# First loads of two stages moved into the stage before, and attention keys stored by blocks of 128 rows

**Profiler page.** One profiled execution on the slowest core, in us unless ns is written; L12 is line 12 of the kernel. 1 busy time (PEld: TensorE's weight loads), 2 busy tenths in 40 slices (PEclk: granted clock), 3 DMA queues, 4 the chain that ended last, 5 costly groups with the idle time before them and its releaser, 6 DMA issues. The chain is left out here.

```text
span 2768.5 us, 47024 instructions
## 1 busy us (share of the span) xinstructions
PE 2564.0 (93%) x15072; PEld 2354.0 (85%) x15072; DVE 1637.3 (59%) x3297; ACT 1055.5 (38%) x1997; POOL 167.1 (6%) x246
## 2 busy tenths in 40 slices
PE   6999799986997969995999989999999999999998
PEld 5888699986987857884999989999999978888885
DVE  5342365445775866666899986667666654333332
ACT  4444322224653232223555554445554442111110
POOL 0000100001000740110000000000000000000000
PEclk9999899997998979997999999999999999999999
DMA  5443632228443553445877778887788764223221
GB/s 200 138 154 124 202 134 97 72 67 193 112 119 93 169 202 130 162 142 181 265 250 245 243 266 279 255 256 251 241 257 257 244 200 135 80 78 88 84 80 51
DMA packets 411942, 470.49 MB, mean 170 GB/s; under 512 B 37995, under 2 KB 345181, under 8 KB 411827
## 3 DMA queue, kind: packets, MB, share of 16 engines
q1 hardware_dynamic: 395634, 415.88, 48.5%
q0 software_dynamic: 14480, 50.79, 5.5%
q10 hardware_dynamic: 1728, 2.56, 0.3%
HBM read 314.48 MB, written 157.57 MB: 171 GB/s over the span
## 5 line engine op out<-in xcount | busy, mean ns | idle before, releaser
L2329 PE MATMUL fu_ps_a<-fu_x_hi,fu_w 128*128 128x354 f32 (+1 forms) x1056 | 347.6, 329 | 44.7 <-ACT fu_part L2092 17.6
L2331 PE MATMUL fu_ps_a<-fu_x_hi,fu_w 128*128 128x354 f32 (+1 forms) x1056 | 345.7, 327 | 0.0
L2330 PE MATMUL fu_ps_a<-fu_x_lo,fu_w 128*128 128x354 f32 (+1 forms) x1056 | 345.2, 327 | 0.0
L107 PE MATMUL fd_ps_y<-fu_fd_w,fu_fd_h_hi 128*128 128x512 f32 (+1 forms) x748 | 292.9, 392 | 6.9 <-PEq L1751 6.2
L108 PE MATMUL fd_ps_y<-fu_fd_w,fu_fd_h_hi 128*128 128x512 f32 (+1 forms) x748 | 292.2, 391 | 0.0
L109 PE MATMUL fd_ps_y<-fu_fd_w,fu_fd_h_lo 128*128 128x512 f32 (+1 forms) x748 | 292.0, 390 | 0.0
L2520 DVE TENSOR_TENSOR fu_fd_h_lo<-fu_fd_h_raw,fu_fd_h_hi 128x256 fp32r<-128x256 f32 (+1 forms) x185 | 76.9, 416 | 311.4 <-ACT fu_fd_h_hi L2490 311.2
L2329 PEld LDWEIGHTS fu_ps_a<-fu_x_hi,fu_w 128*128 128x128 f32 x1056 | 200.7, 190 | 53.2 <-ACT fu_part L2092 18.6
L2490 ACT CAST fu_fd_h_hi<-fu_fd_h_raw 128x256 fp32r<-128x256 f32 (+1 forms) x185 | 74.0, 401 | 404.9 <-PE fd_ps_y L109 398.0
L107 PE MATMUL pf_ps_y<-pf_xt_hi,pf_w_hi 128*128 128x304 f32 (+1 forms) x728 | 221.5, 304 | 4.3 <-DVE pf_xt_lo L622 2.2
L109 PE MATMUL pf_ps_y<-pf_xt_hi,pf_w_lo 128*128 128x304 f32 (+1 forms) x728 | 220.7, 303 | 0.0
(11 more groups left out here) (327 smaller groups left out, 5772.2 us busy)
## 6 DMA issues: line engine op xcount, KB each, us to landing
fu_w<-fu_w_split SPq DMA_DIRECT2D x176, 512.0 KB, 4.4
fu_w_raw<-ffn_w_in SPq DMA_DIRECT2D x132, 512.0 KB, 5.7
fu_w_split<-fu_w SPq DMA_DIRECT2D x44, 1024.0 KB, 4.4
fu_fd_h_raw<-h_t SPq DMA_DIRECT2D x176, 128.0 KB, 2.1
h_t<-fu_val SPq DMA_DIRECT2D x88, 176.0 KB, 1.9
fu_fd_raw<-ffn_w_out SPq DMA_DIRECT2D x22, 512.0 KB, 4.4
x_rows<-pr_xr SPq DMA_DIRECT2D x16, 512.0 KB, 2.8
xt<-pr_xt SPq DMA_DIRECT2D x16, 512.0 KB, 4.0
```

Source lines behind the costliest of these rows:

```text
L107: pe.matmul(out, lhs_hi, rhs_hi, start=first, stop=False)
L2329: pe.matmul(out, wh, xh, start=first and k == 0, stop=False, skip_group_check=True)
L2330: pe.matmul(out, wh, xl, start=False, stop=False, skip_group_check=True)
L2331: last = pe.matmul(out, wl, xh, start=False, stop=k == KH - 1, skip_group_check=True)
```

**Starting point.**

| what | value |
|---|---|
| time, median of 3 | 2773.49 us (2771.89 to 2778.73) |
| profiled execution | 2770.0 us |
| its span | 2768.5 us |
| TensorE busy | 2564.0 us, 93% |
| VectorE busy | 1637.3 us, 59% |
| ScalarE busy | 1055.5 us, 38% |
| mean rate of the DMA queues | 170 GB/s |
| granted TensorE clock, mean | 0.966 |

**Reference program.**

```python
q, k, v, z, xbc, dt_raw, u, vc = split_cols(x @ w_in, IN_SIZES)   # x: layer-normed rows; q, k, v: 6 heads x 64
o_a = band_attention_prompt(q, k, v, attn_rel_bias)   # own 64 rows and the 512 before them
...
s = jnp.einsum('bcqhd,bckhd->bchqk', qc, kb).astype(jnp.float32) * ATT_SCALE
s = s + rel_bias_lookup(table, rel)[None, None]
p = jax.nn.softmax(s, axis=-1).astype(vb.dtype)
o = jnp.einsum('bchqk,bckhd->bcqhd', p, vb)
```

**Modification.**

- `project_rows` has new work. After its second tile GpSimd builds the extended bias table and its rows by query (before: in `project_features`), and loads the first four blocks of `project_features`' weights over the memory of its own raw weights, which are split by then. After the last row tile has been asked for, GpSimd loads the first 304 columns of `xt`. Ahead of the last tile ScalarE and VectorE split weight block 0 and the first half of those columns.
- `project_features` splits only the weight blocks 1 to 7 and the second half of its first rows. In its first group seven output blocks go together and not eight, and TensorE's waits for free banks are looser. GpSimd loads attention's bias, the queries of tiles 0 and 1, and keys and values of tiles 0 to 2, over weights and rows that are no longer read, and masks the bias.
- `attention` keeps its keys as `[128, 17, 5 * 384]`: for each block of 128 rows the six heads' `hi`, the six heads' `lo` and the values. A score over 512 keys reads four pieces of 128 with a stride. Loads of cached keys and the copies of caches move from the start to tile 5.

```diff
 def project_rows(nc, d):
+        d["pf_w_raw"] = m.over("pf_w_raw", raw_at, [P, 4, PFW])
+        d["pf_xt"] = m.over("pf_xt", raw_at + 16 * PFW, [P, 2, KD, PFN])
+        d["pf_w0"] = m.over("pf_w0", HEAD_AT, [P, 2, PFW], F32R)
+        d["pf_xs0"] = m.over("pf_xs0", HEAD_AT + 8 * PFW, [P, 2, KD // 2, PFN], F32R)
...
+                def begin_next():
+                    pool.wait_ge(table_loaded, 16)
...
+                    pool.dma_start(d["rel_ext"], ext[:]).then_inc(ext_stored, 16)
+                    pool.wait_ge(w_lo_done, KD)
+                    for k in range(4):
+                        rows = slice(k * P, (k + 1) * P)
+                        pool.dma_start(d["pf_w_raw"][:, k, 0:2 * AW], d["w_in"][rows, 0:2 * AW]).then_inc(next_loaded, 16)
+                        pool.dma_start(d["pf_w_raw"][:, k, 2 * AW:], d["w_in"][rows, X0:X0 + XBC]).then_inc(next_loaded, 16)
+                    pool.wait_ge(ext_stored, 16)
...
+                    pool.dma_start(d["bias_rows"], by_query).then_inc(bias_stored, 16)
+                tiles(pool, step, begin_next)
+                pool.wait_ge(xt_stored[0], 32)
+                pool.wait_ge(xt_stored[1], 16)
+                pool.dma_start(d["pf_xt"][:, 0], d["xt"][:, :, 0:PFN]).then_inc(next_xt_loaded, 16)
...
+                def next_hi():
+                    act.wait_ge(next_loaded, 16 * 8)
+                    act.copy(d["pf_w0"][:, 0], d["pf_w_raw"][:, 0]).then_inc(next_hi_done, 1)
+                    act.wait_ge(next_xt_loaded, 16)
+                    act.copy(d["pf_xs0"][:, 0], d["pf_xt"][:, 0, 0:KD // 2]).then_inc(next_hi_done, 1)
+                tiles(act, step, None, next_hi)
...
 def project_features(nc, d):
-                for k in range(KD):
-                    if k in (1, 3):
-                        ks = half_features(k // 2)
-                        sp.dma_start(xt[:, 0, ks, :], d["xt"][:, ks, 0:GN]).then_inc(first_xt_loaded[k // 2], 16)
-                    if k >= 4:
-                        sp.wait_ge(w_hi_done, k - 3)
-                        sp.wait_ge(w_lo_done, k - 3)
+                for k in range(4, KD):
+                    wait_if(sp, w_hi_done, k - 4)
+                    wait_if(sp, w_lo_done, k - 4)
...
+                pool.dma_start(bias[:], d["bias_rows"].rearrange("h p c -> p h c")).then_inc(bias_loaded, 16)
...
+                for t in range(2):
+                    for part, at in (("qk_hi", 0), ("qk_lo", HD)):
+                        pool.dma_start(at_q[at:at + HD, t].bitcast(F32), by_head[part][:, 0:HEADS, tile_rows(t)]).then_inc(q_loaded, 16)
+                pool.wait_ge(xt_lo_done, NG + 1)
+                for t in range(READY):
+                    for e, part in enumerate(("qk_hi", "qk_lo")):
+                        for at in (0, HD):
...
+                            pool.dma_start(k_part.bitcast(F32), by_head[part][:, HEADS:, tile_rows(t)]).then_inc(kv_loaded, 16)
...
-                        wait_if(pe, evac_done, NM * g + j - 4)
+                        wait_if(pe, evac_done, NM * g + j - (4 if j < 5 else 12 if j < 8 else 7))
...
 def attention(nc, d):
-                load_keys(sp, Band(0), 0)
+                load_keys(sp, Band(READY), READY % 2)
...
-                load_queries(act, Band(0), 0)
-                act.dma_start(bias[:], d["bias_rows"].rearrange("h p c -> p h c")).then_inc(bias_loaded, 16)
...
-                        pe.matmul(out, queries, k_hi[:, h, b.key_cols(c, w)], start=True, stop=False)
-                        last = pe.matmul(out, queries, k_lo[:, h, b.key_cols(c, w)], start=False, stop=True)
+                        blks, n = b.key_blocks(c // P, -(-w // P)), min(w, P)
+                        pe.matmul(out, queries, keys(0, h, blks, n), start=True, stop=False)
+                        last = pe.matmul(out, queries, keys(1, h, blks, n), start=False, stop=True)
```

More of the change, by code:

```diff
@@ L51 @@
 N_IN = G0 + CW
+PFW, PFN, READY = 2 * AW + XBC, 304, 3
+HEAD_AT = 206304
 def wait_if(eng, sem, value):
@@ L119, in project_rows @@
 def project_rows(nc, d):
+    d["sbuf_base"] = nc.sbuf_base
+    d["steps"] = {name: nc.alloc_sbuf_tensor(f"dt_{name}", [P, NT + 1, HEADS], F32)
+                  for name in ("dt", "dta", "ncum", "ecum", "dts", "etot")}
     with nc.cleanup_on_exit(), ExitStack() as ctx:
@@ L124, in project_rows @@
         NW = 1024 + HEADS + CW
+        raw_at = m.here()
         w_raw = m.sb("w_raw", [P, KD, NW])
+        d["raw_at"] = raw_at
+        d["pf_w_raw"] = m.over("pf_w_raw", raw_at, [P, 4, PFW])
+        d["pf_xt"] = m.over("pf_xt", raw_at + 16 * PFW, [P, 2, KD, PFN])
+        d["pf_w0"] = m.over("pf_w0", HEAD_AT, [P, 2, PFW], F32R)
+        d["pf_xs0"] = m.over("pf_xs0", HEAD_AT + 8 * PFW, [P, 2, KD // 2, PFN], F32R)
+        ext = m.sb("ext", [HEADS, WIN + P])
+        d["bias_rows"] = nc.dram_tensor("pf_bias_rows", (HEADS, P, WIN), F32, kind="Internal").ap()
         w_hi, w_lo = m.sb("w_hi", [P, KD, NW], F32R), m.sb("w_lo", [P, KD, NW], F32R)
@@ L150, in project_rows, with tiles @@
         y_stored = [m.sem("y_stored0"), m.sem("y_stored1")]
+        table_loaded, ext_done, ext_stored, bias_stored = m.sem("table_loaded"), m.sem("ext_done"), m.sem("ext_stored"), m.sem("bias_stored")
+        next_loaded, next_xt_loaded, next_hi_done, next_lo_done = (m.sem("next_loaded"), m.sem("next_xt_loaded"),
+                                                                   m.sem("next_hi_done"), m.sem("next_lo_done"))
+        assert m.here() <= HEAD_AT
         def half(t):
             return t // 2
-        def tiles(eng, step):
+        def tiles(eng, step, then=None, before_last=None):
             step(0, 0, 0)
             step(1, 1, 0)
+            if then:
+                then()
             with eng.Fori(1, 7) as i:
@@ L163, in tiles @@
             for t in (14, 15, 16):
+                if t == NT and before_last:
+                    before_last()
                 step(t, t % 2, t // 2)
@@ L216, in step @@
                         load_x(t + 2, p)
-                tiles(pool, step)
+                def begin_next():
+                    pool.wait_ge(table_loaded, 16)
+                    lo, hi = WIN - P - 1, WIN - P - 1 + REL
+                    pool.tensor_copy(ext[:, 0:lo], ext[:, lo:lo + 1].to_broadcast([HEADS, lo]))
+                    pool.tensor_copy(ext[:, hi:], ext[:, hi - 1:hi].to_broadcast([HEADS, WIN + P - hi])).then_inc(ext_done, 1)
+                    pool.wait_ge(ext_done, 1)
+                    pool.dma_start(d["rel_ext"], ext[:]).then_inc(ext_stored, 16)
[5 more added lines that the diff above has]
+                    pool.wait_ge(ext_stored, 16)
+                    by_query = bass.AP(d["rel_ext"].tensor, P - 1, [[WIN + P, HEADS], [-1, P], [1, WIN]])
+                    pool.dma_start(d["bias_rows"], by_query).then_inc(bias_stored, 16)
[3 more added lines that the diff above has]
+                pool.dma_start(d["pf_xt"][:, 0], d["xt"][:, :, 0:PFN]).then_inc(next_xt_loaded, 16)
+                pool.wait_ge(next_loaded, 16 * 8)
+                pool.wait_ge(next_xt_loaded, 16)
+                pool.wait_ge(bias_stored, 16)
             @block.scalar
@@ L263, in step @@
                                    ACT.Gelu_apprx_tanh).then_inc(act_out_done, 1)
-                tiles(act, step)
+                def next_hi():
[4 more added lines that the diff above has]
+                tiles(act, step, None, next_hi)
             @block.vector
@@ L327, in step, with next_lo @@
                     dve.tensor_copy(dt_out[:n, p, :HEADS], ps_y[:n, p, 2, 0:HEADS]).then_inc(vdt_done, 1)
-                tiles(dve, step)
+                def next_lo():
+                    dve.wait_ge(next_hi_done, 1)
+                    dve.tensor_tensor(d["pf_w0"][:, 1], d["pf_w_raw"][:, 0], d["pf_w0"][:, 0].bitcast(F32), ALU.subtract)
+                    dve.wait_ge(next_hi_done, 2)
+                    dve.tensor_tensor(d["pf_xs0"][:, 1], d["pf_xt"][:, 0, 0:KD // 2], d["pf_xs0"][:, 0].bitcast(F32),
+                                      ALU.subtract).then_inc(next_lo_done, 1)
+                tiles(dve, step, None, next_lo)
+                dve.wait_ge(next_lo_done, 1)
             @block.tensor
@@ L375, in project_features @@
 def project_features(nc, d):
[L377 to L380, removed]
+    NC_, steps = NT + 1, d["steps"]
     with nc.cleanup_on_exit(), ExitStack() as ctx:
         m = Place(nc, ctx, "pf")
-        GN = 304
+        GN = PFN
         NG = ROWS // GN
@@ L387, in project_features @@
         NQK = 2 * AW // P
-        W = 2 * AW + XBC
+        W = PFW
         dt, dta, ncum, ecum, dts, etot = (steps[name] for name in ("dt", "dta", "ncum", "ecum", "dts", "etot"))
+        raw_at = m.here()
+        assert raw_at == d["raw_at"]
+        w_raw, w_raw_place = d["pf_w_raw"], m.sb("w_raw_place", [P, 4, W])
+        xt, xt_place = d["pf_xt"], m.sb("xt_place", [P, 2, KD, GN])
         dt_bias, a_row = m.sb("dt_bias", [P, HEADS]), m.sb("a_row", [P, HEADS])
```

(171 more changed lines are left out.)

35 lines of the change are left out of this document (11 added, 24 removed).

**Outcome.** The kernel now needs 1.4% less time.

The changed kernel takes 2736.5 us (median of 4 runs, 2732.58 to 2742.76), the kernel before 2774.3 us in the same comparison. The ratio is 0.9864, with a 95% interval of 0.9841 to 0.9887: faster by about 38 us. The profiled executions have spans of 2735.6 and 2768.5 us, 32.9 us apart.

A forecast was written before the change was run, and what follows sets the result against it. TensorE was taken to set the time almost everywhere, so the change could act only where it stands still, at two seams: 12 + 22 - 4 = 30 us gained, so 2743 us, range 2728 to 2760.

The forecast's parts named there:

- First seam: Into feature projection: products begin 9 us earlier with weights and half the rows already split, plus 3 us after; 12 us gained.
- Attention's first bias addition: At attention's start: with bias, queries and keys in place it runs at about 619.5 us, not 635.80; 16 us gained.
- The second wait for keys: Early in attention: TensorE's other key wait, 9.6 us, shrinks, but tile 2's queries still come late; 6 us gained.
- The cost in `project_rows`: Weights and bias rows in GpSimd's queue delay row tile 4's load by 32 us; 4 us of standstill lost.
- The extra splits: In `project_rows`: about 7 us of added ScalarE and VectorE work falls under matmuls, so no time is lost.
- The way to slower: Attention: keys in four strided blocks slow about 400 score matmuls, 60 us, to about 2803 us; chance of slower 0.04.

**Why the prediction was right, and where it was not.**

The main cause of the gain is attention's start. The profiled spans differ by 32.9 us: 41.6 were gained, 29.3 of them at attention's start, and 8.7 lost in `project_rows`. The medians differ by 38 us, and the other 5 us are scatter between executions, of which one of each kernel was profiled. Attention's part has two causes that work apart from each other. Bias, queries, keys and values loaded during feature projection bring the first bias addition from 17.5 to 1.6 us after the stage begins; with these loads alone put back it was 16.0, and the kernel took 2754.0 us in place of 2736.5, while the stretch to tile 4's first addition stayed at 31.0. And the loads of cached keys, which nothing needs until the last tile, no longer fill the DMA engines while the first tiles' queries and keys are due: from the first bias addition to tile 4's it takes 29.3 us and not 42.6. With the loads of cached keys alone put back, the DMA engines' busy share was 1.09 and 1.24 from 622 to 627 and from 627 to 632 us, where the changed kernel shows 0.30 and 0.41, and TensorE waited 7.9 us for tile 2's queries.

Point by point:

- First seam, forecast 12 us since the first weights and rows of feature projection are split a stage earlier: right. The gap ahead of the first product shrank by 9.2 us (forecast 9), and the rest of the stage by 2.3 (forecast 3). This is read from the two traces; no run put this seam back alone.
- Attention's first bias addition, forecast 16 us earlier since its bias, queries and keys are loaded during feature projection: right, 16.0.
- The second wait for keys, forecast 6 us of a wait of 9.6: mis-sized. It gave 13.3 us, the whole wait and some 3 us of matmuls at a lower clock behind it. Tile 2's additions ran over 10.6 us before, with a granted clock of 0.50 and 0.56 from 655 to 665 us, and over 7.6 after, at 1.00. The prediction held that late queries would keep part of the wait. The moved loads of cached keys took it away: moved alone in the kernel before they shortened this leg from 42.6 to 31.3 us, and put back alone in the changed kernel they lengthened it from 29.3 to 39.6.
- The cost in `project_rows`, forecast 4 us: mis-sized, 8.7 us, and its mechanism failed. The prediction had the weights and the bias rows stand in GpSimd's queue ahead of the load of row tile 4. That load did take 21.2 us, where most take 3.8, but no wait of VectorE for it shows. What waited was the normalisation of tile 3, for the store of tile 1's rows in another queue, whose buffer it writes. That store took 14.8 us (3.2 before) beside the 2 MB copy of bias rows, and VectorE waited 11.04 us for it. Behind VectorE TensorE waited 4.63 us and then ran at a granted clock of 0.50 from 65 to 70 us, before at 1.00. Issued from ScalarE's queue the copy made a wait of 8.06 us all the same; issued at the end of the stage it made one of 10.16 us there. Written with 128 queries and not 6 heads outermost, in a kernel that mirrors the bias for this trial, it landed in 16.1 us and not 24.1, and the stage reached its last tile 7.0 us earlier. The remaining 1.7 us arise ahead of the first tile, where TensorE's first transposition starts at 15.52 us and not 13.87; the bias table, now read at the very start (4.5 KB, 8.5 us to landing), is the new traffic there, but this was not tried by itself.
- The extra splits, forecast to fall under matmuls: right. ScalarE's and VectorE's are done by 282.95 and 285.10 us, and ScalarE then waits 7.62 us for TensorE ahead of the last tile.
- The way to slower, score matmuls that read their keys in four strided pieces: it did not come. One head takes 2.33 us in steady tiles, before and after.

The two wrong sizes, a gain put 7 us too low and a cost put 5 us too low, nearly cancel, which is luck; that, as well as the two terms that were right, brought the forecast of 2743 near the measured 2736.5.

**What to carry to other kernels.**

Work on a seam between two stages from both sides: load what the next stage needs first, and take out of its first microseconds all that it needs late. Here the second, a move of a few lines, gave 10 to 11 us of its own stretch in the two kernels in which it was tried alone, beside 16 for the first. And a bulk transfer moved off one seam landed here on the stores of the stage that it was moved into: look at who waits for a buffer to come free there, and at the shape in which the transfer is written.

**What the runs showed of the hardware.**

A memory-to-memory copy of 768 pieces of 2560 bytes behaved differently in two forms. With the 6 heads as outermost dimension it took 24.1 us to land, and a 512 KB store beside it took 14.8 us; with the 128 queries outermost, read in the other order, they took 16.1 and 10.6 us. From 53 to 55 and from 55 to 57 us the DMA engines' busy share was 0.46 and 0.38 in the first form, and 0.91 and 1.06 in the second; in the first it stayed at 0.38 to 0.39 until 65 us, about when that copy landed. The Trainium skill, page DMA: Bandwidth & Descriptors, section on why a DMA increments its semaphore by 16, says that a transfer takes the largest number of engines up to 16 that divides the outermost sizes of both sides. By that rule 6 engines carry the one form and 16 the other, which fits the shares (6 of 16 is 0.375); no view here shows which engine moved what.

The same short gap left TensorE's clock alone in one execution and halved it in another. Where attention turns the cached keys, between 785 and 830 us, TensorE is 3.6 to 3.8 us short of work in each of the eight traces. In the changed kernel the granted clock stays at its full level (windows of 5 us, clock third from the end):

```profile
790.00:795.00 5.00, 3.23 (x23) 2.40 (x24) 2.58 (x4) 2.52 (x5) 0.00 (x0) 1.00 0.13 30
795.00:800.00 5.00, 3.60 (x28) 3.17 (x27) 3.10 (x8) 3.11 (x7) 0.00 (x0) 1.00 0.00 0
800.00:805.00 5.00, 5.00 (x44) 4.82 (x43) 3.87 (x13) 2.84 (x7) 0.54 (x1) 1.00 0.11 39
```

With the copy of the bias rows issued at the end of `project_rows`, and the same code here, it falls to the lower level, 0.50 or 1.2 GHz, for some 15 us, and 24 matmuls run in 5 us in place of 44:

```profile
790.00:795.00 5.00, 3.37 (x28) 2.76 (x26) 2.90 (x8) 1.92 (x4) 0.00 (x0) 1.00 0.64 116
795.00:800.00 5.00, 2.79 (x15) 2.03 (x14) 2.58 (x4) 2.75 (x6) 0.00 (x0) 0.84 0.00 0
800.00:805.00 5.00, 5.00 (x24) 4.81 (x23) 2.14 (x7) 1.40 (x3) 0.54 (x1) 0.50 0.00 0
```

From the first addition of tile 4 to attention's last output that execution took 198.2 us and the changed kernel's 190.2. These 8.0 us are nearly all by which their stretches from there to the end differ, 2097.6 and 2089.3 us. The changed kernel's is the only one of the eight profiled executions in which the clock did not fall at this gap. That is luck in its favour of up to 8 us, so a difference of a few microseconds between two times says little by itself here. Three of its four runs have a mean granted clock of 0.973, the slowest (2742.76 us) 0.969. What decides whether the clock falls is not shown.
